# The last attention's first two score pairs and its factors, placed among the query projection

## The edit

The class takes its two waits as functions of the head (`query_ready`, `factor_ready`). The scores of pairs 0 and 1, both of head 0, are issued on TensorE ahead of the projection of head 7, and their maxima on VectorE in the same step. The factors of heads 0 to 5 are made in that step; heads 6 and 7 get their sums in another PSUM bank (`late_sums`) and their factors at the end. The rotation of head 6 moves from before the sums of head 7 to behind them. PSUM banks are chosen by setting `k.banks.turn`. ScalarE and VectorE wait for all eight heads (`t_q`) before the rest of the pairs.

```diff
--- before.py
+++ after.py
@@ -3223,10 +3223,11 @@
 
 
 
-    def __init__(self, k, pairs, Q, KS, VS, HT, RQ, neg_lam, probs, turned, ready, values_ready, free):
-        self.k, self.pairs, self.Q, self.KS, self.VS, self.HT, self.RQ, self.neg_lam = k, pairs, Q, KS, VS, HT, RQ, neg_lam
-        self.probs, self.turned = probs, turned
-        self.ready, self.values_ready, self.free = ready, values_ready, free
+    def __init__(self, k, pairs, Q, KS, VS, RQ, neg_lam, probs, query_ready, factor_ready):
+
+        self.k, self.pairs, self.Q, self.KS, self.VS, self.RQ, self.neg_lam = k, pairs, Q, KS, VS, RQ, neg_lam
+        self.probs, self.query_ready, self.factor_ready = probs, query_ready, factor_ready
+        self.keys_ready, self.values_ready = k.keys_ready, k.values_ready
         (self.sc, self.hid, self.mx, self.neg, self.ex, self.rc, self.ratio, self.cm, self.tn, self.kept, self.pv, self.fin,
          self.sq) = (k.event("pair_" + n) for n in (
              "scores", "hidden", "max", "shift", "exp", "recip", "ratio", "combined", "turned", "kept", "values", "result",
@@ -3243,14 +3244,20 @@
         h, q = self.pairs[i]
         return self.HT[:, q, h * 128:(h + 1) * 128]
 
+    def pe_first(self):
+
+        k = self.k
+        k.pe.wait_ge(self.keys_ready)
+        for i in range(2):
+            for b in (2 * i, 2 * i + 1):
+                k.pe.wait_ge(k.banks.swap(b, None))
+            self.pe_scores(i)
+
     def pe_program(self):
         k, n = self.k, len(self.pairs)
-        before = [k.banks.swap(b, None) for b in range(8)]
-        for t in self.ready:
-            k.pe.wait_ge(t)
-        for t in before:
-            k.pe.wait_ge(t)
-        for i in range(n + 3):
+        for b in range(4, 8):
+            k.pe.wait_ge(k.banks.swap(b, None))
+        for i in range(2, n + 3):
             if i < n:
                 self.pe_scores(i)
             if 0 <= i - 2 < n:
@@ -3260,6 +3267,7 @@
 
     def pe_scores(self, i):
         k, (h, q) = self.k, self.pairs[i]
+        k.pe.wait_ge(self.query_ready(h))
         k.pe.wait_ge(self.ex.at(2 * (i - 1)))
         for c in range(2):
             r = slice(64 * c, 64 * c + 64)
@@ -3280,17 +3288,14 @@
         k, (h, q) = self.k, self.pairs[i]
         k.pe.wait_ge(self.kept.at(i + 1))
         k.pe.wait_ge(self.fin.at(i - 1))
-        for t in self.values_ready:
-            k.pe.wait_ge(t)
+        k.pe.wait_ge(self.values_ready)
         for c in range(q + 1):
             ins = k.T.matmul(k.ps[:, 6 + i % 2, 0:128], self.turned[i % 3][:, 128 * c:128 * c + 128],
                              self.VS[:, c, h * 128:(h + 1) * 128], start=(c == 0), stop=(c == q))
         ins.then_inc(self.pv.sem, 1)
 
     def act_program(self):
-        k, n = self.k, len(self.pairs)
-        for t in self.free:
-            k.act.wait_ge(t)
+        n = len(self.pairs)
         for i in range(n + 3):
             if 0 <= i - 2 < n:
                 self.act_keep(i - 2)
@@ -3308,6 +3313,7 @@
     def act_exp(self, i):
         k, nk, m, (h, q) = self.k, self.nk(i), self.small(i), self.pairs[i]
         k.act.wait_ge(self.tn.at(i - 2))
+        k.act.wait_ge(self.factor_ready(h))
         k.act.wait_ge(self.neg.at(i + 1))
         for c in range(2):
             k.A.activation(self.probs[i % 3][:, c, 0:nk], k.ps[:, 2 * (i % 2) + c, 0:nk], ACT.Exp, bias=m[:, 2 + c:3 + c],
@@ -3322,11 +3328,10 @@
             .then_inc(self.sq.sem, 1)
 
     def dve_program(self):
+
         k, n = self.k, len(self.pairs)
-        for t in self.free:
-            k.dve.wait_ge(t)
         for i in range(n + 3):
-            if i < n:
+            if 1 < i < n:
                 self.dve_max(i)
             if 0 <= i - 1 < n:
                 self.dve_combine(i - 1)
@@ -3338,6 +3343,7 @@
 
     def dve_max(self, i):
         k, nk, m, (h, q), s = self.k, self.nk(i), self.small(i), self.pairs[i], 2 * (i % 2)
+        k.dve.wait_ge(self.factor_ready(h))
         k.dve.wait_ge(self.sc.at(i + 1))
         k.V.memset(k.ps[0:64, s:s + 2, nk - 64:nk], -1e30).then_inc(self.hid.sem, 1)
         k.dve.wait_ge(self.hid.at(i + 1))
@@ -3405,8 +3411,14 @@
             queries = RopedHeads(k, scope, "wq", source.ready, H, q_gain, lambda m: Q[:, m, :], table, turn, loaded)
             root, rstd, cl, fl = (k.event("queries_" + n) for n in ("root", "rstd", "columns", "floor"))
             pair = k.bones[:, 0:128:64]
+            k.banks.turn = 7
             sums, before_sums = k.banks.hold(fl.at(2))
-            floor, column_bank = k.SM[:, 96:100], []
+            floor, column_bank, late_sums = k.SM[:, 96:100], [], []
+            spare = k.XC[:, :, :].rearrange("p a n -> p (a n)")
+            probs = [spare[:, 0:1024], spare[:, 1024:2048], k.TMP[:, 2:4, :].rearrange("p a n -> p (a n)")]
+            attend = DiffPairs(k, [(h, q) for h in range(8) for q in (3, 2, 1, 0)], Q, KS, VS, RQ, neg_lam,
+                               [p.rearrange("p (a n) -> p a n", a=2) for p in probs], lambda h: queries.raw.at(h + 1),
+                               lambda h: rstd.at(2 if h < 6 else 4))
 
             def pe_columns():
 
@@ -3416,23 +3428,61 @@
                 source.pe_columns(b).then_inc(cl.sem, 1)
 
             def pe_sum(m):
-                k.pe.wait_ge(before_sums)
+
+                if m == 6:
+                    late_sums.extend(k.banks.take(fl.at(3)))
+                b, before = (sums, before_sums) if m < 6 else late_sums
+                k.pe.wait_ge(before)
                 k.pe.wait_ge(queries.sq.at(m + 1))
                 for q in range(4):
-                    ins = k.T.matmul(sums[:, 16 * q + 2 * m:16 * q + 2 * m + 2], queries.square(m)[:, 128 * q:128 * q + 128],
+                    ins = k.T.matmul(b[:, 16 * q + 2 * m:16 * q + 2 * m + 2], queries.square(m)[:, 128 * q:128 * q + 128],
                                      pair, start=True, stop=True)
                 ins.then_inc(queries.summed.sem, 1)
 
+            def act_factor(part):
+
+                r = RQ[:, 0, :, 12 * part:12 + 4 * part]
+                k.act.wait_ge(fl.at(2 + part))
+                k.A.activation(r, r, ACT.Sqrt).then_inc(root.sem, 1)
+
+            def dve_mean(part):
+                o, b = slice(12 * part, 12 + 4 * part), late_sums[0] if part else sums
+                k.dve.wait_ge(queries.summed.at(8 if part else 6))
+                k.dve.wait_ge(fl.at(1))
+                k.V.scalar_tensor_tensor(out=RQ[:, 0, :, o], in0=b[:, 0:64].rearrange("p (a b) -> p a b", a=4)[:, :, o],
+                                         scalar=1.0 / 64,
+                                         in1=floor.unsqueeze(2).broadcast_to([P, 4, (12, 4)[part]]), op0=ALU.mult,
+                                         op1=ALU.add).then_inc(fl.sem, 1)
+
+            def dve_factor(part):
+                r, n = (RQ[:, i, :, 12 * part:12 + 4 * part] for i in range(2))
+                k.dve.wait_ge(root.at(part + 1))
+                k.V.reciprocal(r, r).then_inc(rstd.sem, 1)
+                k.dve.wait_ge(rstd.at(2 * part + 1))
+                k.V.tensor_scalar(n, r, -1.0, None, ALU.mult).then_inc(rstd.sem, 1)
+
             def pe_program():
                 for m in range(9):
+                    if m == 6:
+                        k.banks.turn = 4
+                    if m == 7:
+                        attend.pe_first()
+                        k.banks.turn = 4
                     if m < 8:
                         queries.pe_main(m)
+                    if m == 7:
+                        k.banks.turn = 6
+                    if m == 8:
+                        k.banks.turn = 5
                     if m == 0:
                         lambda_pe()
                         pe_columns()
                     if m:
                         pe_sum(m - 1)
-                        queries.pe_turn(m - 1)
+                    for x in {0: (), 7: (), 8: (6, 7)}.get(m, (m - 1,)):
+                        if x == 7:
+                            k.banks.turn = 4
+                        queries.pe_turn(x)
 
             def act_program():
                 for m in range(8):
@@ -3440,10 +3490,10 @@
                     if m == 0:
                         lambda_act()
                         k.act.wait_ge(lv.at(4))
+                    if m == 7:
+                        act_factor(0)
                     queries.act(m)
-                r = RQ[:, 0, :, :].rearrange("p a b -> p (a b)")
-                k.act.wait_ge(fl.at(2))
-                k.A.activation(r, r, ACT.Sqrt).then_inc(root.sem, 1)
+                act_factor(1)
 
             def pool_program():
                 for t in loaded:
@@ -3459,41 +3509,39 @@
                         lambda_dve()
                         for t in loaded:
                             k.dve.wait_ge(t)
-                    if m:
+                    if m == 7:
+                        dve_mean(0)
+                        dve_factor(0)
+                        attend.dve_max(0)
```

(31 more changed lines are left out.)

## The computation

```python
def diff_attention(h, k, v, w_q, q_norm, lq1, lq2, lk1, lk2, sub_norm, w_o, cos, sin, lambda_init):
    q = (h @ w_q).reshape(B, S, N_HEADS, 2, HEAD_DIM)
    q = apply_rope_2(rmsnorm_2(q, q_norm), cos, sin) * (HEAD_DIM ** -0.5)
    ...
    def one_block(args):          # 128 queries
        scores = jnp.einsum('bhcqd,bhckd->bhcqk', qb, k, ...)
        mask = key_chunk[None, :] <= q_chunk[:, None]        # chunks of 64
        p = jax.nn.softmax(jnp.where(mask, scores, -jnp.inf), axis=-1)
        attn = p[:, :, 0] - lam * p[:, :, 1]
        return jnp.einsum('bhqk,bhkd->bhqd', attn, vf)
    ...
    o = rmsnorm_2(o, sub_norm, SUBLN_EPS) * (1.0 - lambda_init)
    return o.reshape(B, S, D_MODEL).astype(h.dtype) @ w_o
```

## The kernel as it stood

| what | value |
|---|---|
| time, median of 3 runs (range) | 3873.72 us (3871.31 to 3874.3) |
| the profiled execution: its time / its span | 3868.01 us / 3866.7 us |
| busy over the span: TensorE / VectorE / ScalarE / GpSimd | 97% / 51% / 35% / 10% |
| chain that ended last, TensorE's share | 87% |
| 3350 to 3355 us: TensorE busy of 5.00, granted clock | 2.19, 1.00 |
| 3355 to 3360 us: TensorE busy of 5.00, granted clock | 2.52, 0.60 |
| 3360 to 3365 us: TensorE busy of 5.00, granted clock | 3.29, 0.50 |
| 3365 to 3370 us: TensorE busy of 5.00, granted clock | 5.00, 0.53 |
| 3420 to 3440 us: TensorE busy of 20.00, granted clock | 14.13, 1.00 |

### One profiled run, no edit

The page is one execution under the profiler, slowest core; times in us unless marked ns, Lnnn a source line. Parts: engine busy times, 40 slices in busy tenths (PEclk is TensorE's granted clock), DMA queues, the critical chain, the costliest instruction groups (busy, mean ns, idle before and its releaser), DMA issues.

```text
span 3866.7 us, 44910 instructions
## 1 busy us (share of the span) xinstructions
PE 3753.1 (97%) x18180; PEld 3040.4 (79%) x18180; DVE 1962.8 (51%) x3056; ACT 1335.9 (35%) x2193; POOL 388.3 (10%) x296
## 2 busy tenths in 40 slices
PE   7999999999999998999999999999999999879999
PEld 4868777888887866788888876888877888658888
DVE  5456567755546355544443357534443344474343
ACT  3245443323234334323332236322233223473222
POOL 0000002750000010000010011100020001101000
PEclk8999999999999989999999999999999999899999
DMA  5200012343322201233333332333222332103332
GB/s 211 93 28 1 1 50 85 126 134 120 123 91 73 63 28 39 82 98 98 93 98 98 99 98 77 93 98 98 90 91 88 98 98 93 61 17 98 94 98 92
DMA packets 105821, 329.99 MB, mean 85 GB/s; under 512 B 11536, under 2 KB 13200, under 8 KB 105616
## 3 DMA queue, kind: packets, MB, share of 16 engines
q1 hardware_dynamic: 103024, 320.38, 26.1%
q10 hardware_dynamic: 2592, 6.74, 0.5%
HBM read 324.99 MB, written 2.10 MB: 85 GB/s over the span
## 4 chain that ended last, share of the span: by engine, by line
PE 87%; DVE 4%; ACT 1%; issue 1%; POOL 0%; ACTq 0%; DVEq 0%
PE ps L673 24%; PE ps L674 24%; PE ps L675 24%; PE ps L1514 2%; PE ps L1499 1%; PE ps L1489 1%; PE ps L1490 1%; PE ps L1394 1%; PE ps L1396 1%; PE ps L1395 1%; PE ps L2591 1%; PE ps L2555 1%; PE ps L2589 1%; DVE t L3344 1%; DVE t L843 1%; DVE t L829 1%
## 5 line engine op out<-in xcount | busy, mean ns | idle before, releaser
L673 PE MATMUL ps<-t 128*128 128x512 f32 (+1 forms) x4576 | 1730.9, 378 | 27.4 <-DVE t L843 15.3
L674 PE MATMUL ps<-t 128*128 128x512 f32 (+1 forms) x4576 | 1711.3, 374 | 0.0
L675 PE MATMUL ps<-t 128*128 128x512 f32 (+1 forms) x4576 | 1709.8, 374 | 0.0
L673 PEld LDWEIGHTS ps<-t 128*128 128x128 f32 x4576 | 867.4, 190 | 208.1 <-DVE t L843 23.5
L674 PEld LDWEIGHTS ps<-t 128*128 128x128 f32 x4576 | 868.2, 190 | 154.9 <-issue 6.5
L675 PEld LDWEIGHTS ps<-t 128*128 128x128 f32 x4576 | 867.2, 190 | 152.9
L297 DVE TENSOR_TENSOR t<-t 128x1024 fp32r<-128x1024 f32 (+1 forms) x517 | 649.1, 1256 | 441.4 <-ACT t L288 438.2
L288 ACT ACTIVATE t<-t 128x1024 fp32r<-128x1024 f32 (+1 forms) x517 | 533.2, 1031 | 777.0 <-PE ps L675 674.9
L1258 POOL TENSOR_TENSOR t<-t 128x512 f32<-128x512 f32 x88 | 113.9, 1295 | 1218.0 <-ACT t L1245 1218.0
L1288 DVE SCALAR_TENSOR_TENSOR t<-ps,t 128x512 f32<-128x512 f32 x96 | 66.4, 692 | 236.3 <-PE ps L675 236.3
L1248 ACT ACTIVATE t<-t 128x512 fp32r<-128x512 f32 x88 | 55.6, 632 | 339.9 <-DVE t L1278 339.9
(11 more groups left out here) (375 smaller groups left out, 3299.7 us busy)
## 6 DMA issues: line engine op xcount, KB each, us to landing
t<-w_s_up SPq DMA_DIRECT2D x176, 512.0 KB, 3.5
t<-w_up SPq DMA_DIRECT2D x88, 512.0 KB, 3.6
t<-w_ada SPq DMA_DIRECT2D x160, 256.0 KB, 3.0
t<-w_s_down SPq DMA_DIRECT2D x64, 512.0 KB, 3.5
t<-w_down SPq DMA_DIRECT2D x32, 512.0 KB, 3.6
t<-w_s_down SPq DMA_DIRECT2D x32, 384.0 KB, 3.0
t<-w_ada SPq DMA_DIRECT2D x16, 512.0 KB, 10.6
t<-w_rec_in SPq DMA_DIRECT2D x16, 512.0 KB, 3.6
```

The costliest lines, as they stand in the source:

```text
L673: k.T.matmul(out, wh, hh, start=(i == 0), stop=False)
L674: k.T.matmul(out, wh, hl, start=False, stop=False)
L675: ins = k.T.matmul(out, wl, hh, start=False, stop=(i == len(kts) - 1))
```

## On the chip

New time over old: 0.9978, so close to no change.

| | changed kernel | kernel before, timed with it | ratio, 95% interval |
|---|---|---|---|
| first timing | 3862.35 us median of 8 (3858.61 to 3867.1) | 3871.1 us median of 8 (3867.64 to 3876.37) | 0.9978 [0.9967, 0.9988] |
| second timing (last experiment) | 3868.03 us median of 12 (3861.24 to 3872.85) | 3870.73 us median of 17 (3862.21 to 3876.83) | 0.999 [0.9981, 0.9999] |

The kernel is faster, by 8.75 us by the medians of the first timing and by 2.7 by those of the second. The profiled execution of the first took 3865.41 us, with a span of 3864.1.

A forecast was written before the change was run, and what follows sets the result against it. TensorE bounds the whole kernel, but a chain of engine hops bounds the entry; 3.4 us removed, less delays of 1.9 and 0.95, gave 0.5 us, or 1.8 if the load slips; likely gain 1: 3872.6 us, between 3868.0 and 3877.0.

The forecast's parts named there:

- The starting time: Whole kernel: the forecast of 3872.6 us starts from 3873.72 us for the kernel before, with a likely gain of 1 us.
- What delays the last head: Projection of head 7 ends 1.9 us later for the early scores; rotation of head 6 behind the sums adds 0.95 us.
- The table load: ScalarE ahead of the first exponential: load of 1.28 us still waits for all heads; gain 0.5 us, or 1.8 if it slips.
- likeliest case: Entry into the pairs: load stays behind the wait for all heads, exponential near 3359.0 to 3359.1 us, gain about 0.5 us.
- side case: Entry into the pairs: the table load slips ahead of the wait for all heads, gain 1.8 us.
- The first fall of the clock: First group of four pairs: half clock again after some 6 us idle; moving its end one group, 1 to 2 us.
- The range: Whole kernel: between 3868.0 and 3877.0 us, with chance 0.92 for a time within 0.2%.

The follow-up runs named there:

- last experiment: The changed kernel, unchanged, timed a second time against the kernel before: 3868.03 us median of 12, ratio 0.999 [0.9981, 0.9999].
- nine passes: Both kernels with last-but-one feed-forward block and last attention run nine times, r unused matmuls ahead of pass r: medians 8450.99 us before, 8429.57 us changed.
- passes at a fixed distance: Both kernels with last-but-one feed-forward block and last attention run five times in a row: medians 6140.23 us before, 6133.69 us changed.

## Looking back

### Why the prediction was wrong

**The main cause of the measured outcome.** Of the 8.75 us of the first timing 2.1 are the change's own: the first exponential of the pairs starts sooner, as ScalarE's table load runs ahead of it. Most of the rest is a higher granted clock in those eight runs, mainly ahead of the change; the second timing has 2.7 us in all. I count from ScalarE's square of head 5, up to which both kernels do the same work. The time from there to the first exponential is the entry into the pairs, and from there to the table load behind the pairs is the stretch.

First, the first exponential starts sooner: 23.49 us behind that square instead of 25.58 on average, over nine entries at nine moments within one program of each kernel. That is a gain of 2.1 us, with 23.48 or 23.49 us in every entry of the changed kernel. In the first pair of traces it is 1.86 us: 4.70 us are taken off the way from the last head to the exponential (4.73 us before, 0.03 after), and the last head is ready 2.84 us later.

Second, the clock in the stretch. In the first pair of traces the stretch is 4.4 us shorter, because the kernel before had two falls of TensorE to the half clock behind the one at the entry, and the changed one had none. With nine moments of entry in one program the stretch was 85.50 us before and 85.42 after, so the falls go with the moment of entry; from nine moments an effect of the order of the work up to about 1.5 us isn't excluded (an estimate from their scatter). Where the program itself enters the pairs, four traces of each kernel give 1.92 us for the entry and 1.63 for the stretch, 3.55 us in all. That fits the second timing (ratio 0.999, 95% interval 0.9981 to 0.9999); the 1.63 can't be told from chance by four traces.

Third, the clock ahead of the change, which is most of what lies between this and the 8.75 us of the first timing. Forty-nine runs of the kernel before, made with the experiments, took 3876.5 us on average where the granted clock was 0.975 over the whole run, 3869.8 us at 0.978 and 3863.9 us at 0.980: by a straight line through all of them 2.5 us for each 0.001. Their mean is 0.9776. The eight runs of the changed kernel in the first timing lay between 0.978 and 0.981, 0.9799 on average; the twelve of the second had 0.9782. By that line the clock of the first eight is worth some 5.8 us against the usual one, an estimate from these figures. At equal clock the changed kernel lies 1.6 and 1.3 us under the line in the two timings. Two traces of the changed kernel, one of each timing, show where such time goes: their spans are 3864.1 us at a clock of 0.979 and 3871.2 us at 0.976. The windows up to the square of head 5 (start and end; length; busy us with instructions of TensorE, its weight loads, VectorE, ScalarE, GpSimd; granted clock; share of DMA; GB/s):

```profile
0.00:3338.04 3338.04, 3262.70 (x15917) 2648.94 (x15917) 1699.98 (x2613) 1139.21 (x1797) 341.31 (x263) 0.98 0.28 87
```

```profile
0.00:3345.11 3345.11, 3271.96 (x15917) 2655.43 (x15917) 1700.12 (x2613) 1139.89 (x1796) 341.51 (x263) 0.98 0.27 87
```

The spans differ by 7.1 us, and 7.07 of them lie ahead of the square of head 5, where the same 15,917 matmuls took 9.3 us more of TensorE's time; entry, stretch and the rest agree within 0.05 us. By this, most of the first timing's 8.75 us was luck and not the change: the same kernel had an ordinary clock in the second timing. Why the first eight runs had a higher one stays open, and the clocks of the kernel before in the first timing aren't known.

**The starting time: too high.** The prediction's sum, 3872.6 us with a gain of 1, starts from 3873.72, the median of three runs. The eight runs of the kernel before beside the first timing have a median of 3871.1. So 2.6 of the 10.25 us between the forecast of 3872.6 us and the measured 3862.35 are in the start, and the other 7.6 in the gain.

**What delays the last head: right.** The prediction put the last head 1.9 us later for the scores placed ahead of its projection and 0.95 for the rotation behind the sums, 2.85 together. Measured from the square of head 5, it is 2.84 us (head 7 ready after 20.61 us before, 23.45 after).

**The table load: wrong.** This is the step that failed in the change's own gain. The likeliest case kept ScalarE's table load of 1.28 us behind the wait for all heads, a gain of 0.5 us; the load slipping ahead was the side case, with 1.8, and the sum took 1 us, between the two. It slipped, and the entry gained 1.86 us: the load ran at 3356.56 us, behind the last square root and 5.0 us ahead of the exponential. In the trace the load waits for the semaphores of the shift and of the factors, and the exponential itself for the one that counts the heads done. The kernel before has the same waits, but there the shift is the last thing to come.

With ScalarE made to wait for the last factors ahead of the load, and nothing else moved in the changed kernel, the entry went from 23.48 back to 25.18 us; about 0.44 us of that are the factors, which come behind the last head, and 1.28 the load. With the load right behind the last head, as the prediction had it, these rows put the entry at 24.7 us (an estimate), 0.6 us short of the 25.34 of before. So the prediction had the price of its likely case right and the load's place wrong.

The page "ScalarE: Activation LUTs" of the Trainium skill, section "What ACT_TABLE_LOAD costs", states about 1283 ns for the load, and the traces agree with 1.28 us. The further drain of some 1.4 us that it adds isn't seen here, and the measurement decides: the exponential of the kernel before began 0.01 us behind the load, and its table load behind the pairs began 0.02 us behind the instruction ahead of it.

**The first fall of the clock: right.** The half clock was forecast again for the first group of pairs, from TensorE's unbroken idle time ahead of pair 2, some 6 us. The idle time was 5.39 us, and the granted clock 0.50 from 3360 to 3370 us. Moving the end of this fall by a group of four pairs, 10.3 us at full clock, was priced at 1 to 2 us. It never moved so far: in all traces with the fall it ended 31.2 to 36.4 us behind the square of head 5.

**The later falls: left out.** The prediction let the clock move only by the end of that first fall. What moved the stretch were falls behind it: in the traces of the two kernels it took 83.97 to 84.71 us without one, 85.72 to 86.36 with one and 88.57 to 88.80 with two. The first trace of the kernel before had two and that of the changed kernel none.

**The range: too narrow, and from the wrong spread.** Its lower end, 3868.0 us, was set beside three runs of the kernel before that lay within 3 us. Over all timings, single runs of that kernel spread over 17 us (3859.68 to 3876.83), so a median of few runs moves by some us with nothing changed. The first timing came out 5.65 us under the range, and the second, 3868.03, on its edge and within the 0.2% that the prediction held likely.

The Trainium skill says in "TensorE: Matmul & The Clock Gate", section "What's actually happening", that the chip judges TensorE's activity on a rhythm of its own which doesn't restart with a kernel. The nine passes fit that: the same 360 matmuls of the changed kernel took between 58.41 and 65.07 us of TensorE's time, with nothing changed but the moment of entry.

### What to carry to other kernels

Where a stage alternates between engines and TensorE's clock falls in it, one pair of traces can't tell a gain of 2 us from luck: count each stage from an event that both traces share, and run the stage several times at different moments in one program, so that the means can be compared. Ahead of a new table on ScalarE, look which waits the load carries and which the instruction behind it: what the load waits for should be done early. Look at the granted clock of whole runs too before a difference of medians is put down to a change: here 0.001 of it went with 2.5 us. And keeping TensorE busy with unused matmuls while it waits is a cheap way to price its clock; here seven matmuls of 128x512, whose results nobody reads, took the kernel before to 0.9985 of its time (0.9973 to 0.9996), with nothing else moved.

### What was not expected of the hardware

The stage of the pairs, from the first exponential to the table load behind it, took 83.97 to 88.80 us with the same matmuls, even between passes within one program. The steps are near 2 us each, one for every later fall of the granted clock to one half. The moment repeats: passes at a fixed distance had the same falls four times in a row, in both kernels. And the 15,917 matmuls ahead of the square of head 5, the same in every trace, brought that square between 3327.66 and 3345.11 us.
